# One load of the encoder memory with sixteen transposes, scores between the last tiles of the turned K, and recurrent input products in halves

**Profile.** The page is one execution under the profiler, slowest core; times in us unless marked ns, Lnnn a source line. Parts: engine busy times, 40 slices in busy tenths (PEclk is TensorE's granted clock), DMA queues, the critical chain, the costliest instruction groups (busy, mean ns, idle before and its releaser), DMA issues.

```text
span 322.4 us, 10052 instructions; the slowest of 8 cores (321.0 to 322.4 us)
## 1 busy us (share of the span) xinstructions
PE 293.6 (91%) x4536; PEld 246.3 (76%) x4536; DVE 143.6 (45%) x302; ACT 130.0 (40%) x240; POOL 12.8 (4%) x42
## 2 busy tenths in 40 slices
PE   8999979999997996989999997999999999996782
PEld 7668778797886885989999996999966756855351
DVE  2666446889866878632265323102613022020203
ACT  3634737777575775700146212121334132130310
POOL 0034000000000000000020000000200000000000
PEclk9799999999999999999999999999999999997997
DMA  7999999999999999999999999999999999999951
GB/s 180 306 330 341 330 337 331 308 330 337 337 351 321 339 343 338 339 342 305 334 339 339 340 342 327 345 328 345 339 316 327 345 336 337 338 334 344 326 182 33
DMA packets 16637, 102.74 MB, mean 319 GB/s; under 512 B 1874, under 2 KB 2258, under 8 KB 5843
## 3 DMA queue, kind: packets, MB, share of 16 engines
q1 hardware_dynamic: 16144, 99.87, 92.8%
q10 hardware_dynamic: 452, 2.24, 2.1%
HBM read 101.84 MB, written 0.26 MB: 317 GB/s over the span
## 4 chain that ended last, share of the span: by engine, by line
PE 77%; DMA 14%; issue 3%; DVE 2%; SPq 1%; ACT 1%; DVEq 0%
PE ps L566 32%; PE ps L572 13%; DMA ring<-in_stream 10%; PE ps L586 7%; PE ps L588 7%; PE ps L587 6%; PE ps L777 4%; PE ps L813 4%; DMA ring<-in_single 3%; PE ps L786 1%; SPq L536 1%; DVE lw_lo L1103 1%; PE ps L674 1%; ACT lw_hi L889 1%; PE ps L796 1%
## 5 line engine op out<-in xcount | busy, mean ns | idle before, releaser
L566 PE MATMUL ps<-xw,ring 128*64 128x68 f32 x1536 | 48.6, 223 | 7.4 <-issue 7.4
L566 PEld LDWEIGHTS ps<-xw,ring 128*64 128x64 f32 x1536 | 46.8, 137 | 10.9 <-issue 10.9
L566 PE MATMUL ps<-act,ring 128*64 128x68 f32 x1152 | 41.7, 229 | 4.4 <-DMA ring<-in_stream 3.1
L566 PEld LDWEIGHTS ps<-act,ring 128*64 128x64 f32 x1152 | 37.9, 141 | 8.0 <-issue 6.4
L586 PE MATMUL ps<-x_hi,lw_hi 128*128 128x512 f32 x64 | 25.8, 404 | 2.4 <-DVE lw_lo L1103 2.4
L572 PE MATMUL ps<-act,ring 128*128 128x68 f32 x224 | 28.0, 278 | 0.0
L572 PEld LDWEIGHTS ps<-act,ring 128*128 128x128 f32 x224 | 26.1, 191 | 1.0
L588 PE MATMUL ps<-x_hi,lw_lo 128*128 128x512 f32 x64 | 25.8, 403 | 0.8 <-issue 0.8
L587 PE MATMUL ps<-x_lo,lw_hi 128*128 128x512 f32 x64 | 25.6, 400 | 0.0
L1135 DVE SCALAR_TENSOR_TENSOR u<-ps,par,u 128x511 f32<-128x511 f32 (+2 forms) x24 | 18.0, 748 | 2.7 <-ACT u L934 2.1
L1342 DVE TENSOR_SCALAR gs<-gs,edge 128x8 f32<-128x8 f32 x6 | 1.4, 231 | 36.6 <-ACT gs L1041 36.6
(11 more groups left out here) (223 smaller groups left out, 485.4 us busy)
## 6 DMA issues: line engine op xcount, KB each, us to landing
ring<-in_stream SPq DMA_DIRECT2D x61, 1024.0 KB, 29.6
over_mem<-in_stream SPq DMA_DIRECT2D x12, 1024.0 KB, 34.5
ring<-in_single SPq DMA_DIRECT2D x18, 512.0 KB, 18.6
more<-in_stream SPq DMA_DIRECT2D x9, 1024.0 KB, 33.0
ring<-in_xt SPq DMA_DIRECT2D x3, 512.0 KB, 8.2
ring<-in_gates SPq DMA_DIRECT2D x2, 512.0 KB, 18.8
mem_t<-in_memt ACTq DMA_DIRECT2D x1, 1024.0 KB, 11.8
mem_n<-in_memn ACTq DMA_DIRECT2D x1, 1024.0 KB, 17.9
```

Source lines behind the costliest of these rows:

```text
L566: ins = mm(o[c:c + COLS], w[:, c:c + COLS], rhs, start=first, stop=last)
```

**Old kernel.**

| what | value |
|---|---|
| time, median of 2 runs | 333.39 us (326.72 and 340.05) |
| the profiled execution's own time | 325.03 us |
| its span, slowest core (core 5) | 322.4 us (cores 321.0 to 322.4) |
| TensorE matmul busy | 293.6 us (91%) |
| VectorE, ScalarE busy | 143.6 us (45%), 130.0 us (40%) |
| chain that ended last | PE 77%, DMA 14%, issue 3%, DVE 2% |
| HBM read over the span | 101.84 MB |

**Computes.**

```python
# mixer: proj = x @ w_in, split in 7; the recurrent branch:
u = causal_dwconv(lru_in, lru_conv_w) + lru_conv_b
h = rg_lru(u, w_rgate, b_rgate, w_igate, b_igate, lru_lambda)   # linear scan over 512 positions
y_lru = (gelu(lru_gate) * h) @ w_lru_out
y_sc = (sc_b * causal_dwconv(sc_c * sc_h, sc_conv_w)) @ w_sc_out
merged = sigmoid(g_lru + b_merge[0]) * y_lru + sigmoid(g_sc + b_merge[1]) * y_sc
x = layer_norm(ALPHA * x + merged @ w_mix_out)                  # x (512, 1024)
# cross-attention, 4 heads of 256
q = x @ w_q;  k = mem @ w_k;  v = mem @ w_v                     # mem (256, 1024)
probs = softmax(q_head @ k_head.T / 16)
x = layer_norm(ALPHA * x + (probs @ v) @ w_xo)
# feed-forward, width 3072
ffn = (gelu(causal_dwconv(x @ w_ffn_gate) + b) * (x @ w_ffn_up)) @ w_ffn_down
x = layer_norm(ALPHA * x + ffn)
```

**Change tried.** The copy `mem_n` is no longer loaded. TensorE makes it from `mem_t` with 16 transposes in four groups; ScalarE and VectorE read each group out of PSUM as high and low part. The scores are cut into halves of four blocks and stand between the last three turned-K tiles and the transposes; the softmax of each group is taken up between them. The memory region's slots become five instead of six, and they join the ring at tile 128 instead of 114 and 130. The last four turned-K tiles are no longer in `FULL`. In the mixer stage the recurrent input product of chunks 2 to 7 is made in two halves on either side of the short-convolution tiles, with the tiles stored in that order, and its reads on ScalarE and VectorE stand later. The warm-up products at the start are 18 instead of 14, and the spreading of the mask stands inside the first recurrent product.

```diff
-MIXER = [("lru", 0)]
-for c in range(KC):
-    MIXER += ([("lru", c + 1)] if c < KC - 1 else []) + [("short", c), ("gates", c), ("lru_gates", c)]
+MIXER = [("lru", 0), ("lru", 1), ("short", 0), ("gates", 0), ("lru_gates", 0)]
+for c in range(1, KC - 1):
+    MIXER += [("lru_half", c + 1), ("short", c), ("lru", c + 1), ("gates", c), ("lru_gates", c)]
+MIXER += [("short", KC - 1), ("gates", KC - 1), ("lru_gates", KC - 1)]
...
-MIXER_TILES = {"short": 3, "gates": 3, "lru": 1, "lru_gates": 0}
+MIXER_TILES = {"short": 3, "gates": 3, "lru": 1, "lru_half": 0, "lru_gates": 0}
...
-OVER_MEM = 6
+OVER_MEM = 5
...
-JOINS = {68: range(SLOTS, SLOTS + MORE), 114: (SLOTS + MORE, SLOTS + MORE + 1),
-         130: range(SLOTS + MORE + 2, SLOTS + MORE + OVER_MEM)}
+JOINS = {68: range(SLOTS, SLOTS + MORE), 128: range(SLOTS + MORE, SLOTS + MORE + OVER_MEM)}
...
-B_S, B_T = (0, 4, 1), (2, 5, 6)
+B_S, B_T, B_MN = (0, 4, 1), (2, 5, 0), (6, 7, 3, 4)
...
-WARM = 14
+WARM = 18
...
-FULL = {N_SCO + (8 * i + 4) // 3 for i in range(22)}
...
-            mem_t = t_mem("mem_t", [P, KC, NM])
-            mem_n = t_mem("mem_n", [P, NM // P, D])
             mt_hi = t_mem("mt_hi", [P, KC, NM], F32R)
             mt_lo = t_mem("mt_lo", [P, KC, NM], F32R)
+            mem_t = t_mem("mem_t", [P, KC, NM])
...
-        FREE |= {SLOTS + MORE + i: w for i, w in enumerate(((memlo_ready, 2), (memlo_ready, 4), (scores_done, NG),
-                                                            (scores_done, NG), (z_done, KC), (z_done, KC)))}
+        FREE |= {SLOTS + MORE + i: w for i, w in enumerate(((scores_done, NG), (scores_done, NG), (mem_turned, 4),
+                                                            (z_done, KC), (z_done, KC)))}
...
-            pe.wait_ge(one_ready, 1)
-            pe.wait_ge(mask_loaded, 16)
-            for i, bank in enumerate(B_MASK):
-                mm(ps[:, bank, :], one_row[:, :], mask_row[:, i * S:(i + 1) * S], start=True, stop=True)
-            mm(ps[:, B_EDGE, 0:1], one_row[:, :], mask_row[:, 2 * S:2 * S + 1], start=True, stop=True).then_inc(mask_spread, 1)
...
-            def lru_input(c):
-                if c >= 2:
-                    pe.wait_ge(u_ready, c - 1)
-                pe.wait_ge(lwlo_ready, c + 1)
-                for k in range(KC):
+            def spread_mask():
+                pe.wait_ge(one_ready, 1)
+                pe.wait_ge(mask_loaded, 16)
+                for i, bank in enumerate(B_MASK):
+                    mm(ps[:, bank, :], one_row[:, :], mask_row[:, i * S:(i + 1) * S], start=True, stop=True)
+                mm(ps[:, B_EDGE, 0:1], one_row[:, :], mask_row[:, 2 * S:2 * S + 1], start=True, stop=True).then_inc(mask_spread, 1)
+            def lru_input(c, ks):
+                if ks[0] == 0:
+                    if c >= 2:
+                        pe.wait_ge(u_ready, c - 1)
+                    pe.wait_ge(lwlo_ready, c + 1)
+                for k in ks:
+                    if c == 0 and k == X_STARTS[1]:
+                        spread_mask()
                     if c == 0 and k in X_STARTS:
                         pe.wait_ge(xlo_ready, X_STARTS.index(k) + 1)
                     w = slice(k * P, (k + 1) * P)
                     last = three(ps[:, B_IN[c % 2], :], (lw_hi[:, c % 2, w], lw_lo[:, c % 2, w]), (x_hi[:, k, :], x_lo[:, k, :]),
                                  k == 0, k == KC - 1)
-                last.then_inc(tile_done, 1)
+                if ks[-1] == KC - 1:
+                    last.then_inc(tile_done, 1)
...
             for what, c in MIXER:
-                if what == "lru":
-                    lru_input(c)
+                if what == "lru_half":
+                    lru_input(c, range(KC // 2))
+                elif what == "lru":
+                    lru_input(c, range(KC) if c < 2 else range(KC // 2, KC))
                 elif what == "lru_gates":
                     lru_gates(c)
...
-            for hd in range(NH):
-                pe.wait_ge(*((q_ready, hd // 2 + 1) if hd else (unfolded, 1)))
-                for half in range(2):
-                    n = N_QT + 2 * hd + half
-                    arrived(n)
-                    for e in range(4):
-                        for k in range(2):
-                            last = product(n, ps[:, B_QT[2 * hd + half], e * WIN:(e + 1) * WIN], block_of(n, 2 * e + k),
-                                           q[:, 2 * hd + k, :], k == 0, k == 1)
-                    last.then_inc(tile_done, 1)
-            pe.wait_ge(memlo_ready, 2)
-            for g in range(NG):
-                heads = (GR * (g + 1) - 1) // N66 + 1
-                pe.wait_ge(qtlo_ready, 2 * heads)
+            def turned_k(i):
+                hd, half = divmod(i, 2)
+                if not half:
+                    pe.wait_ge(*((q_ready, hd // 2 + 1) if hd else (unfolded, 1)))
+                n = N_QT + i
+                arrived(n)
+                for e in range(4):
+                    for k in range(2):
+                        last = product(n, ps[:, B_QT[i], e * WIN:(e + 1) * WIN], block_of(n, 2 * e + k), q[:, 2 * hd + k, :],
+                                       k == 0, k == 1)
+                last.then_inc(tile_done, 1)
+            def scores(g, es=range(KC)):
+                if es[0] == 0:
+                    heads = (GR * (g + 1) - 1) // N66 + 1
+                    pe.wait_ge(qtlo_ready, 2 * heads)
                 rows_g = slice(g * GR, (g + 1) * GR)
-                for e in range(KC):
+                for e in es:
                     last = three(ps[0:GR, B_S[g], 0:NM], (qt_hi[:, e, rows_g], qt_lo[:, e, rows_g]),
                                  (mt_hi[:, e, :], mt_lo[:, e, :]), e == 0, e == KC - 1)
-                last.then_inc(scores_done, 1)
-            for g in range(NG):
+                if es[-1] == KC - 1:
+                    last.then_inc(scores_done, 1)
+            def turn_probs(g):
                 pe.wait_ge(probs_ready, g + 1)
+                if B_T[g] == B_S[0]:
+                    pe.wait_ge(exp_ready, 1)
                 for m in range(NM // P):
                     last = nc.tensor.transpose(ps[:, B_T[g], m * GR:(m + 1) * GR], probs[0:GR, g, m * P:(m + 1) * P],
                                                ident[0:GR, 0:GR])
                 last.then_inc(probs_turned, 1)
-            pe.wait_ge(memlo_ready, 4)
+            def turn_mem(i):
+                if i < 3:
+                    pe.wait_ge(qtlo_ready, 6 + i)
+                else:
+                    pe.wait_ge(exp_ready, 2)
+                for j in range(4):
+                    last = nc.tensor.transpose(ps[:, B_MN[i], j * P:(j + 1) * P],
+                                               mem_t[:, i // 2 * 4 + j, i % 2 * P:(i % 2 + 1) * P], ident[:, :])
+                last.then_inc(mem_turned, 1)
+            for i in range(5):
+                turned_k(i)
+            pe.wait_ge(memlo_ready, 2)
+            scores(0, range(KC // 2))
+            turned_k(5)
+            scores(0, range(KC // 2, KC))
+            turned_k(6)
+            scores(1, range(KC // 2))
+            turned_k(7)
+            turn_mem(0)
+            scores(1, range(KC // 2, KC))
+            turn_probs(0)
+            turn_mem(1)
+            scores(2, range(KC // 2))
+            turn_mem(2)
+            scores(2, range(KC // 2, KC))
+            turn_mem(3)
+            turn_probs(1)
+            turn_probs(2)
             pe.wait_ge(ptlo_ready, NG)
             for e in range(KC):
+                if B_Z[e] in B_MN[1:]:
+                    pe.wait_ge(mnlo_ready, B_MN.index(B_Z[e]) + 1)
                 cols = slice(e * P, (e + 1) * P)
                 for m in range(NM // P):
                     last = three(ps[:, B_Z[e], 0:ROWS], (mn_hi[:, m, cols], mn_lo[:, m, cols]), (pt_hi[:, m, :], pt_lo[:, m, :]),
...
-                if c < KC - 1:
-                    first_tap(c + 1)
+                if c == 0:
+                    first_tap(1)
                 read_short(c)
                 if c == 0:
                     split_gates(0)
                 if 0 < c < KC - 2:
                     split_lru(c + 2)
+                if 0 < c < KC - 1:
+                    first_tap(c + 1)
                 read_gates(c)
...
             act.dma_start(mem_t[:, :, :], memt).then_inc(memt_loaded, 16)
-            act.dma_start(mem_n[:, :, :], memn).then_inc(memn_loaded, 16)
...
-            for i, (hi, raw, here) in enumerate(MEM):
-                act.wait_ge(here, 16)
-                for h in range(2):
-                    fn(half_mem(hi, h), half_mem(raw, h), ACT.Copy).then_inc(memhi_ready, 1)
+            act.wait_ge(memt_loaded, 16)
+            for h in range(2):
+                fn(half_mem(mt_hi, h), half_mem(mem_t, h), ACT.Copy).then_inc(memhi_ready, 1)
...
-            for i in range(2 * NH):
+            def read_turned_k(i):
...
-            for g in range(NG):
+            def exponent(g):
...
-            for g in range(NG):
+            def read_probs(g):
```

(77 more changed lines are left out.)

**Forecast.** The DMA stream was taken to bound the kernel: 1.05 MB fewer saves 3.2 us and the other terms add nothing to the end, so an undisturbed run goes from 325 to 327 us to 323.0 us, range 319.0 to 331.0.

**Outcome.** New time over old: 0.988, so faster.

The changed kernel took 323.2 us (median of all 12 runs) against 326.96 us (median of all 10 runs) for the kernel before. The ratio is 0.988, with a 95% interval of 0.984 to 0.992: faster by 1.2%, about 3.9 us. The forecast was 323.0 us and a change within 2%.

What follows compares the result with a forecast made beforehand.

Steps and rivals of the forecast that it cites:

- The size: Whole kernel: profiled 325.0 us become about 322; an undisturbed run, between 325 and 327 us before, becomes about 323.
- The price of the megabyte: DMA stream: the 1.05 MB no longer loaded are worth 3.2 us at 332 GB/s; the stream ends that much earlier.
- The closing part after the last tile: End of the kernel, after the last streamed tile: its length stays unchanged.
- The transposes: TensorE in attention: sixteen whole transposes add about 4.4 us, scaled from 0.19 us for one of 88 rows.
- TensorE's balance: TensorE: 4.4 us of transposes against 2.25 us idle, partly filled, and 1.7 us saved; about 0.5 us added, absorbed by late DMA waits.
- The two tiles out of the wide form: TensorE: two tiles leave the wide form, 1.93 to 1.10 us each, so 1.7 us saved.
- The recurrent input products in halves: Mixer stage: halved products and later reads move work inside a stage paced by the stream; given nothing.
- the stream paces the stage: Mixer stage: streamed tiles set its pace, so halved products, later reads and warm-up are given nothing.
- The strongest way to a slower result: Attention: two slots open only after the scores, the queue runs dry for 6.3 us; about 329 us. Slower by over 2%: 0.07.

**Why the prediction was right.**

Main cause. On most cores the end is set by the DMA engines, which are busy from the second of the 40 slices of the span to the last tile, and the change reads 1.05 MB less for each core. With only that load taken from the kernel before, the ratio was 0.991 (0.985 to 0.997) and the median core fell from 321.7 to 318.8 us; with the load put back into the changed kernel, read by nothing, the ratio was 0.997 (0.991 to 1.002) and the median core was at 321.7 us again. The changed kernel itself has 0.988 (0.984 to 0.992).

The size. The forecast of 323.0 us rested on 3.2 us taken from an assumed start of about 326 us. In the executions that enter the ratio the kernels measured 326.2 and 322.3 us, 3.9 us apart; that the median of all executions, 323.2 us, lies 0.2 us from the forecast is in part luck. The 0.9 us beyond the load's share (0.991 against 0.988) is not separated from the noise, as the intervals overlap.

The price of the megabyte. It was put at 3.2 us, from 1.05 MB at 332 GB/s. The kernel before with and without the load measured 2.9 us apart by their median cores in one session and 2.4 us in another, and in the changed kernel the last load landed 2.9 us earlier by the medians of the eight cores of a profile. This step held, a little high. The Trainium skill, "DMA: Bandwidth & Descriptors", section Bandwidth, gives each core about 358 GB/s when both cores of a memory domain stream; the traces here have 324 to 343 GB/s in the stretches of attention, below that figure, and no run of one core alone stands beside them.

The closing part after the last tile. It was said to stay, and it did: 10.5 us before and 10.6 after on core 5, while the last awaited tile landed 4.1 us earlier there and 2.3 us earlier on core 4.

The transposes. The sixteen were put at 4.4 us, and this term was mis-sized: the groups of four cover 0.66, 0.60, 0.60 and 0.60 us, together 2.46, and the next product starts 0.35 to 0.43 us after each group's start, so even that is more than they hold up. The estimate divided 0.38 us for two 88-row transposes by two and scaled by the rows. But the listed durations of neighbouring matmuls overlap: each transpose is listed here at 272 ns, and yet four of them take 0.60 us, so 0.11 us for each after the first. The Trainium skill, "TensorE: Matmul & The Clock Gate", Part 4, puts a bf16 transpose of 128x128 at about 275 ns within a kernel; the duration in this trace, of float32, agrees, but as a price of each in a group it would be almost twice too high.

TensorE's balance. It was forecast at 0.5 us of added work that later waits absorb; the sum took off the whole 2.25 us of idle time in attention, though it called them only partly filled. The smaller transposes should have made the balance a saving; instead only about 0.4 us of idle time was filled, since the last group's softmax is still awaited behind the last scores, and the first product with V's weights begins 1.2 us later on core 4. The two misses point opposite ways, and that they did no harm is no merit of the sum. On seven of eight cores of the changed kernel later waits for tiles absorbed the difference, as forecast; on the eighth TensorE no longer waited at the end, and it ended 0.9 us later after its last load than the others. With the transposes made twice, 1.7 us more, the median core took 317.7 us, as much as with the load alone taken away (317.6 us) in the same session.

The two tiles out of the wide form (products made 64 columns at a time instead of 128). The forecast was 0.83 us saved for each. The wide products on the ordinary activations went from 224 to 192 and their busy time from 28.0 to 24.0 us, while 64 columns at a time takes 1.10 us a tile against 1.93. This held, off the path.

The recurrent input products in halves, with their later reads, were given nothing. For the median core that stands: with the mixer and the start put back as before it took 317.9 us, against 317.6 us with only the load taken away. For the slowest core, which the time counts, it stays open. With the load gone and the order of the kernel before, four of eight cores no longer waited for their last tiles and ended 2 to 4 us later than the stream asks, so that the one comparable time was 322.4 us, only 1.5 us below the kernel before; with the mixer alone as before it was 322.5 us, 1.4 us below. In the changed kernel, measured in another session, one core of eight was late, by 0.9 us. So the forecast's reason, that the stream paces the stage, held for some cores only, and the new order probably keeps TensorE ahead of the shorter stream; how much of the 3.9 us it carries was not shown.

The strongest way to a slower result was a queue that runs dry in attention, as two memory slots open only with the scores done. It did not come: the DMA share in the changed kernel is 1.00 from 188 to 200 us and 1.00 from 200 to 215, at 324 and 340 GB/s.

**What to carry to other kernels.**

When the DMA engines are busy in every slice, count bytes: a second layout of the same data is worth its megabytes at the measured rate, and the work that makes it on chip is free as long as the compute engine still waits for tiles at the end. Look at that wait on every core, not on one: here one megabyte fewer used it up on four of eight cores with the old order of the work, and on one of eight with the new. A wait that vanishes from the bottleneck's consumer is no gain in itself: on one core 6 us of idle TensorE time left one place, 4 us of it came back at another, and the end did not move for it. Price a matmul inside a group from the group's length over its count, not from one instruction's listed duration.

**What the runs showed of the hardware.**

The clock in the closing part can make TensorE late. Two cores of the changed kernel in the same execution, from 302 to 308 us (busy times, clock, DMA share, GB/s), first core 5, then core 6, and under each the same 16 products:

```profile
302.00:308.00 6.00, 4.31 (x38) 2.51 (x38) 0.42 (x1) 1.10 (x2) 0.00 (x0) 1.00 0.82 279
```

```profile
302.38 1.95 PE L862 MATMUL ps<-over_mem,hf 128*64 128x256 f32 x16
```

```profile
302.00:308.00 6.00, 5.31 (x22) 2.81 (x20) 0.42 (x1) 2.39 (x4) 0.00 (x0) 0.50 0.84 291
```

```profile
306.25 3.21 PE L862 MATMUL ps<-over_mem,hf 128*64 128x256 f32 x16
```

Both had idled shortly before while they waited for tiles, core 5 for 1.15 us before 298.71, core 6 for 2.30 us before 300.96. Core 6 was then granted 0.50, the level of 1.2 GHz, and its 16 products took 3.21 us where core 5's took 1.95. Its last awaited tile was already there at 300.92 us; TensorE then stayed on the chain until 314.23 us, but for 0.6 us of ScalarE, and the core ended at 321.3 instead of 318.4 us. Most of these 2.9 us are not the clock's: the last load of core 6 was issued before its clock fell and landed at 312.5 us, on core 5 at 310.5. Core 6 ended 8.8 us after that landing, core 5 and the six others that waited 7.9 to 8.0, so at most 0.9 us hang on the clock. Core 3, whose clock was 1.00 in this stretch and whose last load landed at 312.8 us, ended at 320.6 us. Why one core's clock fell and the other's did not was not tried.
